# Output projection and expert down projection in three fp32r passes on split operands, residual rows kept in DRAM

## What was changed

Both products use three fp32r passes (high x high, low x high, high x low) in place of one float32 matmul, which the trace shows as two instructions. The tokens' and W_out's high parts are made on ScalarE and the low ones on VectorE; the experts' w2 high part on ScalarE, its low part half on VectorE and half on GpSimd. To make room, the residual rows pass through a ring of three tiles, are stored to DRAM, and come back at the end of the expert stage into two freed w13 slots. Only one slot each of w13 and w2 is filled during the output stage, the others are filled from the start of routing; w2 has three slots in place of four.

```diff
 def stage_output(nc, g, m):
 
     with ExitStack() as ctx:
         sb, psum, sem = allocators(nc, ctx)
         ps = psum("ps_out", [P, 8, HALF])
         wout = m.hT
+        wo_hi = sb("wo_hi", [P, KT, D], F32R)
+        wo_lo = sb("wo_lo", [P, KT, D], F32R)
+        m_hi = sb("m_hi", [P, 2, KT, P], F32R)
+        m_lo = sb("m_lo", [P, 2, KT, P], F32R)
+        xs = sb("x_ring", [P, X_RING, D])
...
+            def load_x(t):
+                sy.dma_start(xs[:, t % X_RING, :], g.x[t * P:(t + 1) * P, :]).then_inc(x_in[t], 16)
+
             for t in range(2):
-                sy.dma_start(m.x2[:, t, :], g.x[t * P:(t + 1) * P, :]).then_inc(x_in[t], 16)
+                load_x(t)
             for dst, src in ((gffn[:], g.gffn), (wrt[:], g.w_rt), (brt[:], g.b_rt)):
                 sy.dma_start(dst, src).then_inc(small_in, 16)
-            for t in range(2, TT):
-                sy.dma_start(m.x2[:, t, :], g.x[t * P:(t + 1) * P, :]).then_inc(x_in[t], 16)
+            for t in range(2, X_RING):
+                load_x(t)
             for t in range(TT):
+                sy.wait_ge(x2_set, t + 1)
+                sy.dma_start(g.x2[t * P:(t + 1) * P, :], xs[:, t % X_RING, :]).then_inc(x2_stored[t % 2], 16)
                 sy.wait_ge(h2_set, t + 1)
+                if 1 <= t <= TT - X_RING:
+                    sy.wait_ge(x2_stored[(t - 1) % 2], 16 * ((t - 1) // 2 + 1))
+                    load_x(t - 1 + X_RING)
                 sy.dma_start(g.h2[t * P:(t + 1) * P, :], h2[:, t % 2, :]).then_inc(h2_stored[t % 2], 16)
                 if t == 0:
                     load_route_constants(sy, g, m)
-                elif t <= W13_SLOTS:
-                    load_up(sy, g, m, t - 1, t - 1, m.w13_in[t - 1])
-                    load_down(sy, g, m, t - 1, t - 1, m.w2_in[t - 1])
-                elif t <= W2_SLOTS:
+                elif t <= W2_FIRST:
+                    if t <= W13_FIRST:
+                        load_up(sy, g, m, t - 1, t - 1, m.w13_in[t - 1])
                     load_down(sy, g, m, t - 1, t - 1, m.w2_in[t - 1])
             for s in range(2):
                 sy.wait_ge(h2_stored[s], 16 * TT // 2)
+                sy.wait_ge(x2_stored[s], 16 * TT // 2)
...
+                pe.wait_ge(m_high, t + 1)
+                pe.wait_ge(m_low, t + 1)
                 for k in range(KT):
-                    pe.wait_ge(w_in[k], 16)
+                    if t == 0:
+                        pe.wait_ge(wo_high, k + 1)
                     for h in range(2):
-                        ins = nc.tensor.matmul(ps[:, 2 * (t % 2) + h, :], m.mT[:, k, t * P:(t + 1) * P],
-                                               wout[:, k, h * HALF:(h + 1) * HALF], start=(k == 0), stop=(k == KT - 1))
+                        nc.tensor.matmul(o(h), m_hi[:, t % 2, k, :], wo_hi[:, k, cols(h)], start=(k == 0), stop=False)
+                    for h in range(2):
+                        nc.tensor.matmul(o(h), m_lo[:, t % 2, k, :], wo_hi[:, k, cols(h)], start=False, stop=False)
+                    if t == 0:
+                        pe.wait_ge(wo_low, k + 1)
+                    for h in range(2):
+                        ins = nc.tensor.matmul(o(h), m_hi[:, t % 2, k, :], wo_lo[:, k, cols(h)], start=False,
+                                               stop=(k == KT - 1))
                 ins.then_inc(summed, 1)
...
+            def split_m(t):
+                if t >= 2:
+                    act.wait_ge(summed, t - 1)
+                nc.scalar.activation(m_hi[:, t % 2, :, :], m.mT[:, :, t * P:(t + 1) * P], ACT.Copy).then_inc(m_high, 1)
+
+            split_m(0)
+            for k in range(KT):
+                act.wait_ge(w_in[k], 16)
+                nc.scalar.activation(wo_hi[:, k, :], wout[:, k, :], ACT.Copy).then_inc(wo_high, 1)
+            split_m(1)
             for t in range(TT):
+                if t + 2 < TT:
+                    split_m(t + 2)
                 act.wait_ge(x2_set, t + 1)
-                nc.scalar.activation(square[:], m.x2[:, t, :], ACT.Square, accum_out=ss[:, t, 0:1]).then_inc(squared, 1)
...
             def residual(t):
                 dve.wait_ge(x_in[t], 16)
                 dve.wait_ge(summed, t + 1)
                 b = 2 * (t % 2)
-                nc.vector.tensor_tensor(m.x2[:, t, :], ps[:, b:b + 2, :].rearrange("p a n -> p (a n)"), m.x2[:, t, :],
-                                        ALU.add).then_inc(x2_set, 1)
-
+                x = xs[:, t % X_RING, :]
+                nc.vector.tensor_tensor(x, ps[:, b:b + 2, :].rearrange("p a n -> p (a n)"), x, ALU.add)\
+                  .then_inc(x2_set, 1)
+
+            def rest_m(t):
+                dve.wait_ge(m_high, t + 1)
+                if t >= 2:
+                    dve.wait_ge(summed, t - 1)
+                nc.vector.tensor_tensor(m_lo[:, t % 2, :, :], m.mT[:, :, t * P:(t + 1) * P], m_hi[:, t % 2, :, :],
+                                        ALU.subtract).then_inc(m_low, 1)
+
+            rest_m(0)
+            for k in range(KT):
+                dve.wait_ge(wo_high, k + 1)
+                nc.vector.tensor_tensor(wo_lo[:, k, :], wout[:, k, :], wo_hi[:, k, :], ALU.subtract)\
+                  .then_inc(wo_low, 1)
+            rest_m(1)
+            dve.wait_ge(small_in, 48)
             residual(0)
             for t in range(TT):
+                if t + 2 < TT:
+                    rest_m(t + 2)
                 if t + 1 < TT:
                     residual(t + 1)
...
+        @block.sync
+        def _(sy):
+            for e in range(W2_FIRST, W2_SLOTS):
+                if e < W13_SLOTS:
+                    load_up(sy, g, m, e, e, m.w13_in[e])
+                load_down(sy, g, m, e, e, m.w2_in[e])
...
-W2_SLOTS = 4
+W2_SLOTS = 3
+W13_FIRST, W2_FIRST = 1, 1
+OVER_SLOT = (N_EXP - 1) % W13_SLOTS
+X2_HOMES = ((N_EXP - 3) % W13_SLOTS, (N_EXP - 2) % W13_SLOTS)
...
-        def down(q, s, ws):
-            for h in range(2):
-                for f in range(2):
-                    ins = nc.tensor.matmul(ps[:, BY + h, :], hidT[s][:, f, :], w2[ws][:, f, h * HALF:(h + 1) * HALF],
-                                           start=(f == 0), stop=(f == 1))
+        def down(pe, q, s, n):
+            cols = [slice(h * HALF, (h + 1) * HALF) for h in range(2)]
+            pe.wait_ge(q["dhi_set"], 2 * n)
+            for f in range(2):
+                for h in range(2):
+                    nc.tensor.matmul(ps[:, BY + h, :], h_hi[s][:, f, :], d_hi[s][:, f, cols[h]], start=(f == 0),
+                                     stop=False)
+            pe.wait_ge(q["hT_rest"], n)
+            for f in range(2):
+                for h in range(2):
+                    nc.tensor.matmul(ps[:, BY + h, :], h_lo[s][:, f, :], d_hi[s][:, f, cols[h]], start=False, stop=False)
+            pe.wait_ge(q["dlo_set"], n)
+            pe.wait_ge(q["dlo2_set"], n)
+            for f in range(2):
+                for h in range(2):
+                    ins = nc.tensor.matmul(ps[:, BY + h, :], h_hi[s][:, f, :], d_lo[s][:, f, cols[h]], start=False,
+                                           stop=(f == 1))
             ins.then_inc(q["y_done"], 1)
+
+
+        def down_rest(eng, q, s, ws, f, name):
+            eng.tensor_tensor(d_lo[s][:, f, :], w2[ws][:, f, :], d_hi[s][:, f, :], ALU.subtract).then_inc(q[name], 1)
...
-                if e >= 2 and e + 2 < N_EXP:
-                    sy.wait_ge(main["y_done"], e - 1)
-                    load_down(sy, g, m, (e - 2) % W2_SLOTS, e + 2, m.w2_in[(e - 2) % W2_SLOTS])
+                if e >= 1 and e - 1 + W2_SLOTS < N_EXP:
+                    sy.wait_ge(main["dlo_set"], e)
+                    sy.wait_ge(main["dlo2_set"], e)
+                    load_down(sy, g, m, (e - 1) % W2_SLOTS, e - 1 + W2_SLOTS, m.w2_in[(e - 1) % W2_SLOTS])
+            for h in range(2):
+                sy.wait_ge(main["lo_set"], UNITS * (N_EXP - 2 + h))
+                sy.dma_start(x2_tiles(m, h), g.x2[h * HALF:(h + 1) * HALF, :].rearrange("(t p) d -> p t d", p=P))\
+                  .then_inc(m.x2_in[h], 16)
...
+                    pool.wait_ge(main["dhi_set"], 2 * e + 2)
+                    if e >= 2:
+                        pool.wait_ge(main["y_done"], e - 1)
+                    down_rest(nc.gpsimd, main, e % 2, e % W2_SLOTS, 1, "dlo2_set")
...
+            def split_down(q, s, ws):
+                for f in range(2):
+                    nc.scalar.activation(d_hi[s][:, f, :], w2[ws][:, f, :], ACT.Copy).then_inc(q["dhi_set"], 1)
...
+            def down_weights(e):
+                act.wait_ge(m.w2_in[e % W2_SLOTS], 16 * (e // W2_SLOTS) + 16)
+                if e >= 2:
+                    act.wait_ge(main["y_done"], e - 1)
+                split_down(main, e % 2, e % W2_SLOTS)
...
+                down_weights(e)
...
+            def h_rest(q, s, n):
+                dve.wait_ge(q["hT_out"], n)
+                v.tensor_tensor(h_lo[s][:].rearrange("p f t -> p (f t)"), ps[:, BH, 0:2 * P],
```

(102 more changed lines are left out.)

7 lines of the change are left out of this document (3 added, 4 removed).

## The computation

```python
  x  = x + W_out( sigmoid(gate_a) * (A @ W_a) + sigmoid(gate_b) * (Bm @ W_b) )
  x  = x + HierMoE(RMSNorm(x))       # top-1 expert group, then top-2 SwiGLU experts inside it
  ...
        xb = t[tok_idx]
        hid = jax.nn.silu(xb @ e_w1[e]) * (xb @ e_w3[e])
        return ((hid @ e_w2[e]) * g_b[:, None]).astype(t.dtype)
  ...
    return rms_norm(x, g_final)
```

## The kernel as it stood

| | us |
|---|---|
| median of 3 runs (1878.65 to 1879.72) | 1879.24 |
| the profiled execution: its own time | 1879.58 |
| its span in the profile | 1877.8 |

### Its profile

The page is one execution under the profiler, slowest core; times in us unless marked ns, Lnnn a source line. Parts: engine busy times, 40 slices in busy tenths (PEclk is TensorE's granted clock), DMA queues, the critical chain, the costliest instruction groups (busy, mean ns, idle before and its releaser), DMA issues. The chain is left out here.

```text
span 1877.8 us, 31190 instructions
## 1 busy us (share of the span) xinstructions
PE 1700.9 (91%) x13060; PEld 1132.3 (60%) x13060; DVE 869.7 (46%) x1567; ACT 690.7 (37%) x1194; POOL 291.8 (16%) x177
## 2 busy tenths in 40 slices
PE   7899999999897999899999999999998499999970
PEld 3357667666683447567666666665456367767750
DVE  2435546464543043778886111111111667666636
ACT  3324244342413011667776110110111266665632
POOL 0012112021120030000001111110000124434413
PEclk9999999999987999899999999999998599999995
DMA  3000010100002153970001311101350189999917
GB/s 147 18 35 2 2 38 3 38 2 2 26 3 95 34 123 91 323 250 1 2 2 40 118 34 56 38 29 70 109 212 34 65 311 350 370 373 370 372 74 279
DMA packets 44119, 213.17 MB, mean 114 GB/s; under 512 B 10980, under 2 KB 17508, under 8 KB 33252
## 3 DMA queue, kind: packets, MB, share of 16 engines
q1 hardware_dynamic: 32468, 186.10, 27.5%
q0 software_dynamic: 11520, 25.19, 3.7%
HBM read 197.09 MB, written 49.81 MB: 131 GB/s over the span
## 5 line engine op out<-in xcount | busy, mean ns | idle before, releaser
L330 PE MATMUL ps_recur<-hT,wr 128*128 128x512 f32 x384 | 181.9, 611 | 12.2 <-DVE bk L881 9.6
L2287 DVE TENSOR_TENSOR we_lo<-w,we_hi 128x1024 fp32r<-128x1024 f32 x128 | 148.6, 1220 | 29.8 <-ACT we_hi L2203 29.8
L2203 ACT ACTIVATE we_hi<-w 128x1024 fp32r<-128x1024 f32 x128 | 125.0, 1050 | 28.5 <-PEq L100 23.9
L1671 DVE TENSOR_TENSOR sg<-ps_merge,sg 128x1024 f32<-128x1024 f32 x16 | 19.6, 1225 | 228.6 <-ACT sg L1642 228.6
L330 PEld LDWEIGHTS ps_recur<-hT,wr 128*128 128x128 f32 x384 | 69.2, 193 | 83.4 <-issue 82.5
L1140 PE MATMUL ps_proj<-hT,wr 128*128 128x512 f32 x256 | 112.4, 602 | 7.9 <-ACTq L1182 7.9
L1731 PE MATMUL ps_out<-hT,mT 128*128 128x512 f32 x256 | 114.4, 607 | 4.2 <-PEq L100 4.2
L2075 PE MATMUL ps_exp<-w,hidT 128*128 128x512 f32 x256 | 115.4, 593 | 1.2 <-ACT hidT L2213 1.2
L1656 POOL TENSOR_TENSOR wg_lo<-wr,wg_hi 128x1024 fp32r<-128x1024 f32 x16 | 41.5, 2620 | 476.6 <-ACT wg_hi L1636 476.6
L1642 ACT ACTIVATE sg<-ps_merge 128x1024 f32<-128x1024 f32 x16 | 16.4, 1024 | 246.1 <-PE ps_merge L1614 246.1
L808 POOL TENSOR_TENSOR moff<-mt,lvl 128x512 f32<-128x512 f32 x40 | 57.8, 1467 | 273.6 <-ACT mt L682 171.6
(11 more groups left out here) (325 smaller groups left out, 3170.1 us busy)
## 6 DMA issues: line engine op xcount, KB each, us to landing
w<-in_w SPq DMA_DIRECT2D x32, 2048.0 KB, 11.2
w<-in_w SPq DMA_DIRECT2D x32, 1024.0 KB, 11.2
y_rows<-in_zeros SPq DMA_DIRECT2D x47, 512.0 KB, 23.7
wr<-in_w_tiles SPq DMA_DIRECT2D x8, 1024.0 KB, 4.8
wr<-in_w_tiles SPq DMA_DIRECT2D x4, 1536.0 KB, 6.9
hT<-in_xT SPq DMA_DIRECT2D x8, 512.0 KB, 6.9
wr<-in_w_tiles SPq DMA_DIRECT2D x8, 512.0 KB, 3.6
wab<-in_w_ab SPq DMA_DIRECT2D x8, 512.0 KB, 3.6
```

Of the source, the lines that this page charges most:

```text
L330: ins = nc.tensor.matmul(ps[:, 6 + h, :], m.wr[:, t, k * P:(k + 1) * P], m.hT[:, k, half(h)], start=(k == 0), stop=(k == KT - 1))
L2203: nc.scalar.activation(both(w_hi[ring][:]), both(raw_unit(s, u)), ACT.Copy).then_inc(q["hi_set"], 1)
L2287: v.tensor_tensor(both(w_lo[ring][:]), both(raw_unit(s, u)), both(w_hi[ring][:]), ALU.subtract)\
```

## A guess before measuring

The prediction took TensorE as the bound in both places, with DMA limiting the experts' gain. From 1879.2 us it took 18 for the output stage and 11 for the experts: about 1850 us, range 1835 to 1867.

## Timing with the edit

About level: a run takes 0.45% less time than it did.

| | us |
|---|---|
| before, median of 6 runs | 1878.95 |
| after, median of 6 runs (1868.01 to 1873.10) | 1870.30 |
| ratio | 0.9955 (0.9944 to 0.9965) |
| profiled execution after: own time, span | 1870.48, 1868.6 |

Faster by 0.45%, 8.6 us, where 29 us were forecast. The experts' first transposes start at 1489.9 us in the trace before and at 1485.0 after: the output stage gave 4.9 us, 0.3 of which already lay ahead of it (the last product of the merge in front starts at 1296.37 and at 1296.05). The rest of the span, 387.9 us before and 383.6 after, gave 4.3.

What follows compares the result with a forecast made beforehand.

Steps and rivals of the forecast that it cites:

- Three fp32r passes: Output stage and experts: a 128x512 product costs 0.675 us instead of 0.90; 128 products save 28.8 us per place, 57.6 at most.
- The first split: Start of the output stage: ScalarE splits tokens and first weights, VectorE takes the rests before the first product, about 3 us.
- The low part of the next token tile: Output stage: its subtraction on VectorE behind the logits copy starts the projection 1.55 us late, tiles 3 to 7, 7.8 us.
- DMA at a share of 0.95: Experts: at share 1.00 the period can't fall below 9.5 us, saving 0.5 of 0.9 us, 15.5 us over 31 periods.
- The chain to x_lo: Experts: x_hi, then the subtraction behind the transposes, close to the shorter w2 block's end, takes some more, leaving 11 us.
- VectorE's new work fits in: Experts: VectorE's one new copy of 128x1024, like ScalarE's two, was said to fit in.
- The way to the other side: Copies on ScalarE, VectorE, GpSimd outlast TensorE's period: 1 us more per expert, output's net halved, 1901 us; chance of slower 0.04.
- The residual rows through DRAM: Stores and reload of the residual rows, 8 MB, were said to fall where DMA is free.

## Afterwards

### Why the forecast of 29 us was wrong: one product mis-sized, a clock that falls behind each wait, and a DMA limit that was almost reached

**The measured outcome.** The change gained 8.6 us, 1878.95 to 1870.30 (ratio 0.9955, 0.9944 to 0.9965). Taking TensorE's passes alone, it should have given about 45 us. The output stage gave back most of its part to waits for the low part of the token tile (m_lo) and to the slow clock behind each of them: with the high and the low part of the tile only made earlier the kernel took 1851.95 us (ratio 0.9866, 0.9849 to 0.9882). The experts gave back most of theirs to two limits, one behind the other, VectorE held up by GpSimd and then the DMA engines: with both relaxed (8 columns on GpSimd, half of w1 and w3 loaded) it took 1852.44 us (0.9872), with either alone 1872.08 and 1867.58.

**Three fp32r passes cost 0.225 us less per product than one float32 matmul, 28.8 us in each place.** The direction was right, the size was not. The prediction divided 3.60 us by eight passes, but such a group's length includes the tail of the last matmul. From start to start a float32 projection of 32 passes takes 13.70 us (two residual adds at 1321.57 and 1335.27 in the trace before), 0.428 each, and 48 fp32r ones 10.85 (1319.66 to 1330.51 after), 0.226 each. A product saves (13.70 - 10.85) / 16 = 0.178 us, 128 of them 22.8 us, 6 us less than forecast in each place. Per expert this is 0.71 us, and with both limits relaxed the period went from 10.02 to 9.32 us, just that.

**The first split costs about 3 us.** Nearly so: the first matmul starts at 1306.45 instead of 1304.4 us, 2.1 us later. By the end of the first tile about 1 us of it was left: its residual add comes 1.9 us earlier than before (1319.66 instead of 1321.57), where a tile saves 2.85.

**The low part of the next token tile stands behind the logits copy and delays five projections by 1.55 us, 7.8 us in all.** Right for four tiles, and nearly in size: they took 1.5 us each. The first took 3.0 us, with VectorE idle until ScalarE had made the high part behind its two evictions; together it is 9.1. In one of the other four ScalarE's copy ended at 1377.17 us, only 0.6 us ahead of the low part's start (1377.73), so the logits copy was not all that held them. This was the only cost that the prediction gave these waits, and here lies the step that failed: before the change TensorE went from the logits into the projection at a granted clock of 1.00; after it, the clock is 0.52 to 0.56 for 3.3 us behind each wait, and eight matmuls take 3.36 us instead of 1.8. That is 1.55 us behind four of the waits and 1.45 behind the first, 7.7 in all. The stage's account is then 22.8 - 9.1 - 7.7 - about 1 for the start = 5, and 4.9 were measured where 18 had been forecast. With the waits taken away the clock stayed at 1.00 and the stage ended 17.8 us earlier, of which 1.2 us lay ahead of it.

The Trainium skill, "TensorE: Matmul & The Clock Gate", section "HAM oscillation — how this bites in real kernels", describes a kernel whose TensorE falls to the slow clock at every wait for data and so starts each tile cold. This trace agrees, with a granted clock of 0.53 behind the waits for m_lo. The waits of that kernel last some 3 to 5 us; here waits of 1.5 us, behind 3.1 us of transposes and 36-column matmuls, were followed by the same fall, and the measurement decides.

**DMA at a share of 0.95 leaves 5%, so the period can fall to 9.5 us.** This step failed too. The prediction took a share of 1.00 as reachable. Over 160 us (1620 to 1780) the kernel before moved 371 GB/s at 0.96; the changed one moved 371 at 0.97, and no kernel with whole loads moved more in that stretch. With the gathers issued earlier it was 377 over another 160 us (1610 to 1770), hardly more. At 9.32 us per expert the same bytes would need about 398 GB/s, an estimate from 370 x 10.02 / 9.32. With all but 8 columns of GpSimd's subtraction taken away the period did fall, to 9.32 us, but only while the weights loaded ahead lasted; from the thirteenth expert on it was 10.45 us at 358 GB/s, above the 10.02 of before. Over the stage it all averages out: 9.95 us per expert before, 9.83 after, 9.92 with 8 columns on GpSimd. Issuing the gathers earlier as well moved the wait from the gathered rows to the scatters and left the time at 1872.36 us. With half of w1 and w3 loaded the limit was gone (0.82, 288 GB/s at a period of 9.32). Why the period behind the stock is longer than the 10.02 us at which the same bytes flowed before, with the share at 0.95, was not settled.

**The chain to x_lo, the low part of the input rows, takes some more, and VectorE's new work fits in.** The limit was VectorE, but not by that chain. GpSimd's subtraction of 2.74 us makes one of VectorE's four weight subtractions take up to 2.67 us instead of 1.21, so the low part of the hidden rows (hT_lo), next in VectorE's order, comes about 0.5 us too late for the second pass of w2. The period stood at 9.79, with half loads to the last expert, and with the gathers alone issued earlier it stayed there. With only 8 columns on GpSimd none of those subtractions took over 1.30 us and the period was 9.32. The prediction had added up the busy times of each engine and not asked whether two operations that overlap keep their lengths. The experts were forecast to give 11 us and gave about 4.

The Trainium skill, "SBUF — State Buffer", section "Who interferes with whom", says that a VectorE instruction with two inputs in SBUF contends with a GpSimd instruction that reads SBUF, since its second input comes through a read port that the two share, and that the order of issue decides which of them blocks. The trace agrees: GpSimd's subtraction is issued first, and the four of VectorE begin 1.26 us before GpSimd's ends and take 1.12 us longer than before.

**The way to the other side, a chain on ScalarE, VectorE and GpSimd that lengthens the period by 1 us, 1901 us.** It did not come over the stage, but half of it was real: GpSimd's part does hold up VectorE. The gain was just not turned into a loss, since TensorE still had 0.23 us per expert to win.

**The residual rows through DRAM fall where DMA is free.** Nothing in the runs speaks against it: without the waits for m_lo no other wait showed up in the output stage but those at its end, which the kernel before has too (4.5 us for h). From the last expert's SiLU to the end of the span it is 64.2 us before and 63.1 after, so the reload of the residual rows added nothing there. Whether it slowed the last experts was not measured by itself.

### What to carry to other kernels

Price a wait on TensorE with what the clock does behind it: here 1.8 us of waiting per tile cost another 1.5, and an instruction moved forward in ScalarE's and VectorE's order gave twice what the change itself had given. Take the cost of a matmul from start to start of equal groups, never from a group's length. Where DMA is at 0.95 with good stock ahead, count the gain of a faster compute loop as nothing until the bytes fall, and before half of an operation is put on GpSimd, look at what VectorE reads from SBUF at that moment.

### What the runs showed of the hardware

- A wait of 1.5 us on TensorE, behind 3.1 us of transposes and 36-column matmuls, was followed by a granted clock of 0.53 over 3.3 us, and so was one of 3.0 us behind 1.0 us of transposes alone (0.56). The same small matmuls without the wait left it at 1.00.
- GpSimd subtracting 128x1024 float32 values (2.74 us) stretched one overlapping VectorE subtraction of that size from 1.21 to as much as 2.67 us. GpSimd's preparation of the gathers and scatters (about 2 us each) did not: in the kernel before it overlaps VectorE's subtractions, which take 1.22 us on average and 1.27 at most.
- With whole loads and one core running, mixed weight loads, gathers and scatters moved at most 371 GB/s between 1620 and 1780 us, whether the share read 0.96 or 0.97, and 377 between 1610 and 1770 with the gathers issued earlier. When the loop asked for more, the 2 MB loads landed after a median of 18.8 us instead of 11.2.
